# A fused two-layer encoder trunk on eight cores: tokens loaded transposed, their norm applied behind the projections, gates spread over the end of the stage

## Chip, cores and metric

The kernel runs as one program on all 8 cores of one Trainium2 chip. Each core computes 256 of the 2048 tokens by itself and talks to no other core. The metric is the device time in microseconds of the slowest core; of several runs the median counts.

## What is computed

The reference is a trunk of two layers on x of 2048 x 1024 floats. Each layer is `h + rmsnorm_post(mixer(rmsnorm_pre(h)))`. For the change only the first layer's input side matters:

```python
hn = rmsnorm(h, norm_pre[0])            # y = x * rsqrt(mean(x*x) + eps) * g
proj = hn @ w_in                        # 1024 -> 3072
q, k, v, u, gate = split(proj)          # 512, 512, 512, 512, 1024 columns
q, k = rope(q), rope(k)                 # 4 heads x 2 components x 64, halves of 32 swapped
a = diff_attention(q, k, v, lam)        # needs k and v of all 2048 tokens
b = multiscale_pool(u, pool_w, scale)   # trailing means minus the token
y = concat(a, b) * silu(gate) @ w_out
```

The second layer is windowed attention on the core's own tokens and a halo of 64.

## The kernel before

A core holds a window of 336 own tokens (16 for pooling, 64 of halo, 256 own) and needs keys and values of the other 1792 too, which it computes itself. The work stands in blocks that end with a barrier of all engines: `input_projection`, `attention_and_pooling`, `layer0_output`, `layer1`. The change is in the first, and in the way it hands over to the second.

**Arithmetic.** Each projection is done in three passes of rounded operands (hi x hi, hi x lo, lo x hi), so a step is 8 slices of 128 input channels by 3 passes, 24 matmuls into one PSUM bank. Weights come as pieces of 128 x 1024 (512 KB). ScalarE rounds a piece (hi, line 414), VectorE or GpSimd subtracts it from the raw piece (lo, line 403).

**Tokens before.** `tiles` are up to 128 tokens by 1024 channels, three of the own window and two for each of seven other blocks of 256. For each, ScalarE takes the sum of squares, Ln and Exp (lines 419 to 424), VectorE scales the tile by this and by the gain (line 519), TensorE transposes it in 8 matmuls into side banks (`turn`, line 631), ScalarE rounds the result (line 430), VectorE subtracts (line 527). In the stream a tile's `turn` stands behind the matmuls of the second and fourth key step of the block before.

**Order.** `steps` is written out: 4 pooling projections (u), 4 of queries (q), then for each of 8 blocks 4 key steps of 256 columns and 2 value steps of 512, then 8 gates. Every engine goes through this list in its own program. Step i uses bank i % 4 and stage buffer i % 4. Pieces of weights are split two own steps ahead, in `split_at`.

**Behind a step.** Queries and keys are rotated: VectorE multiplies the bank by cos (line 606) and four strips of 32 rows by sin (line 609), GpSimd adds (line 498) into the stage buffer, ScalarE rounds (line 440), GpSimd subtracts (line 504), and SyncE stores both to DRAM (lines 326, 330). Values, u and gates are copied by ScalarE (line 468), gates with SiLU; values and gates are stored, u stays in SBUF. ScalarE waits for the older store out of the same buffer before it overwrites it.

**Layout of keys in DRAM.** `k` is (4 heads, 2 components, 2 parts, 64 rows, 2048), so one store goes to a target of 2 x 64 x 256. `load_keys` (line 129) reads one half of a head's keys, 1 MB, in one DMA whose outer dimension is 128.

**Hand-over.** SyncE issues nearly every DMA, in order. In the last gates it loads keys of head 0, halo queries, queries, keys of head 1 and values of head 0; then the block ends. In the next block it waits until the gates are stored, then loads `pool_w` (line 773), values, weights. TensorE's order there is written out too: scores of the halo, scores of the first main unit, two pooling matmuls (line 1045, they wait for `pool_w`), then further scores. Scores of the halo are line 986, of the main units lines 992 and 996.

Of the kernel before, what the change touches and what calls it, by code (L numbers as in the profile page):

```python
# [19 lines left out]
F32 = mybir.dt.float32  # L20
# [5 lines left out]
CORES = 8  # L26
# [122 lines left out]
def input_projection(nc, c, a, d):  # L149

    tiles = [(0, TAIL + HALO, OWN_BUFFER, 0)]
    tiles += [(TAIL + HALO + r, P, OWN_BUFFER, TAIL + HALO + r) for r in range(0, OWN, P)]
    own_tiles = len(tiles)  # L160
    for b in range(1, CORES):
        tiles += [(WIN + (b - 1) * OWN + r, P, b % 2, r) for r in range(0, OWN, P)]

    before_gates = [*range(N_Q, N_Q + N_U), *range(N_Q)]
    steps = [("own", g) for g in before_gates]
# [4 lines left out]
    first_gate_step = len(steps)  # L170
    steps += [("own", g) for g in range(N_Q + N_U, OWN_PIECES)]
    own_step = {step[1]: i for i, step in enumerate(steps) if step[0] == "own"}
    turn_after = {first_step[b - 1] + 1 + 2 * n: own_tiles + 2 * (b - 1) + n for b in range(1, CORES) for n in range(OWN // P)}
    turned_after = {t: i for i, t in turn_after.items()}

    def tiles_before(b):

        return own_tiles + b * (OWN // P)


    own_order = [step[1] for step in steps if step[0] == "own"]
    split_at = {i: [own_order[i + RINGS]] if i + RINGS < len(before_gates) else [] for i in range(len(before_gates))}
    beforehand = own_order[:RINGS] + [K_PIECE, K_PIECE + 1]
    for i, piece in enumerate(range(K_PIECE + 2, PIECES)):
        split_at[i].append(piece)
    for n, g in enumerate(own_order[len(before_gates):]):
        split_at[first_gate_step + n - RINGS if n >= RINGS else first_gate_step - 4 + 2 * n] = [g]
    order = beforehand + [piece for i in sorted(split_at) for piece in split_at[i]]
    place = {piece: n for n, piece in enumerate(order)}

    def pool_splits(piece):

        return piece >= V_PIECE


    splits_with = {piece: sum(pool_splits(other) == pool_splits(piece) for other in order[:n + 1])
                   for piece, n in place.items()}
# [5 lines left out]
    def ropes(i):  # L203
        return steps[i][0] == "k" or (steps[i][0] == "own" and steps[i][1] < N_Q)

    ropes_before = [sum(ropes(j) for j in range(i)) for i in range(len(steps) + 1)]
    NX, RAWS, STAGES = 3, 4, 4
    FIRST_GATE = N_Q + N_U
    with ExitStack() as ctx:
# [6 lines left out]
        w_hi = [sb(f"w_hi{r}", [P, KT, P], F32R) for r in range(RINGS)]  # L216
        w_lo = [sb(f"w_lo{r}", [P, KT, P], F32R) for r in range(RINGS)]
        hn_hi = [sb(f"hn_hi{r}", [P, KT, n], F32R) for r, n in enumerate((OWN, OWN, WIN))]
        hn_lo = [sb(f"hn_lo{r}", [P, KT, n], F32R) for r, n in enumerate((OWN, OWN, WIN))]
        x = [sb(f"x{r}", [P, DM]) for r in range(NX)]  # L220
        gain, junk = sb("gain", [P, DM]), sb("junk", [P, DM])

        stage = [sb(f"stage{r}", [P, BANK], F32R) for r in range(STAGES)]
        rounded = [sb(f"rounded{r}", [P, QN], F32R) for r in range(2)]
        direct = [sb(f"direct{r}", [P, QN]) for r in range(2)]
        rotated = [sb(f"rotated{r}", [P, QN]) for r in range(2)]
        cos = [sb(f"cos{r}", [P, QN]) for r in range(2)]
        sin = [sb(f"sin{r}", [P, QN]) for r in range(2)]
        n_tiles = len(tiles)
        ss, ln, rstd = sb("ss", [P, n_tiles]), sb("ln", [P, n_tiles]), sb("rstd", [P, n_tiles])  # L230

        x_loaded, w_loaded = c.sems("in0_x_loaded", NX), c.sems("in0_w_loaded", RAWS)
        gain_loaded, tables = c.sem("in0_gain_loaded"), c.sems("in0_tables_loaded", 2)
        w_hi_ready, w_lo_ready = c.sem("in0_w_hi_ready"), c.sem("in0_w_lo_ready")
        squared, logged, rstd_ready = c.sem("in0_squared"), c.sem("in0_logged"), c.sem("in0_rstd_ready")
        scaled, turned = c.sem("in0_scaled"), c.sem("in0_turned")
        tile_hi, tile_lo = c.sem("in0_tile_hi"), c.sem("in0_tile_lo")
        product, rotations = c.sem("in0_product"), c.sem("in0_rotations")
        roped, copied = c.sem("in0_roped"), c.sem("in0_copied")
        rounded_ready, rest_ready = c.sem("in0_rounded_ready"), c.sem("in0_rest_ready")  # L240

# [8 lines left out]
        chained, w_pool_ready = c.sem("in0_chained"), c.sem("in0_w_pool_ready")  # L250
        difference_steps = [first_step[n + 1] + HEADS for n in range(N_U)]
        stored, rounded_stored = c.sems("in0_stored", STAGES), c.sems("in0_rounded_stored", 2)
        block = ctx.enter_context(nc.Block())

        def side_bank(t, half):

            return c.bank[half if t == own_tiles - 1 else 4 + 2 * (t % 2) + half]

        def tokens_of(i):

            if steps[i][0] == "own":
                first = 0 if N_Q <= steps[i][1] < N_Q + N_U else TAIL
                return OWN_BUFFER, slice(first, WIN), WIN - first
# [1720 lines left out]
```

## Time and profile before

| | |
|---|---|
| median of 3 runs | 622.55 us (621.79 to 623.05) |
| profiled execution, slowest core, span | 624.3 us |
| spans of the 8 cores | 607.6 to 624.3 us |
| TensorE matmul busy | 535.3 us, 86% |
| weight load busy | 467.0 us, 75% |
| VectorE, ScalarE, GpSimd busy | 57%, 44%, 26% |
| DMA | 81.21 MB, mean 130 GB/s |

The profiled execution's time is told as its span, from the first to the last instruction of the slowest core; it is 1.75 us above the median of the runs. A row of the trace has start and duration in us, then engine, line, operation, output and inputs; in brackets stands how long the engine had been idle and what released it. PE is TensorE, PEld its weight loads, DVE VectorE, ACT ScalarE, POOL GpSimd, SPq SyncE's queue of DMA issues. PEclk is the granted clock as a share of 2.4 GHz.

### The profile page before, as it was taken

The numbers are of one execution on the slowest core, as the hardware profiler recorded it, in microseconds if no ns is written. First come the engines' busy times: TensorE is split into PE (matmuls) and PEld (weight loads), VectorE is DVE, ScalarE is ACT, GpSimd is POOL, SyncE is SP. The second block draws the span as 40 slices with busy tenths as digits, with TensorE's granted clock in tenths as the row PEclk, the third lists the DMA queues.
The fourth block names the chain that finished last, engine by engine and source line by source line (L and its number), as shares of the span: only waits on it lengthen the run. The fifth ranks groups of instructions, "written<-read, shape, count | busy, mean of one in ns | idle before, by whom it ended". The sixth has DMA issues, their size and how long they took to land. (4 is left out here: it accounts for less than half of the span.)

```text
span 624.3 us, 8494 instructions; the slowest of 8 cores (607.6 to 624.3 us)
## 1 busy us (share of the span) xinstructions
PE 535.3 (86%) x3088; PEld 467.0 (75%) x3088; DVE 357.4 (57%) x700; ACT 274.7 (44%) x653; POOL 163.9 (26%) x204
## 2 busy tenths in 40 slices
PE   1898999899898989965775989999798879799895
PEld 1788898888898889855773767777576569699674
DVE  2656853627456473411214876777543669967773
ACT  4553231322233131131223885868642654466652
POOL 1036303122030321310001553443410105652101
PEclk9999999898999999978786999999798888999798
DMA  8788241414153321326998301420194116663041
GB/s 216 225 267 289 90 129 67 147 50 149 48 150 80 120 89 47 99 78 186 216 236 282 136 2 44 160 68 15 44 312 158 34 67 177 177 207 102 35 134 68
DMA packets 48267, 81.21 MB, mean 130 GB/s; under 512 B 6482, under 2 KB 33234, under 8 KB 48226
## 3 DMA queue, kind: packets, MB, share of 16 engines
q1 hardware_dynamic: 48226, 80.67, 42.0%
q8 instruction: 25, 0.41, 0.3%
q14 instruction: 16, 0.13, 0.1%
HBM read 61.98 MB, written 16.25 MB: 125 GB/s over the span
## 5 line engine op out<-in xcount | busy, mean ns | idle before, releaser
L665 PE MATMUL bank<-in_hn_hi,stock 128*128 128x256 f32 x512 | 98.7, 291 | 0.0
L665 PEld LDWEIGHTS bank<-in_hn_hi,stock 128*128 128x128 f32 x512 | 84.0, 199 | 0.3
L440 ACT ACTIVATE in_rounded<-in_stage 128x256 fp32r<-128x256 f32 (+1 forms) x36 | 15.2, 423 | 147.3 <-DMA k<-in_rounded 80.2
L665 PE MATMUL bank<-stock,in_hn_hi 128*128 128x512 f32 x256 | 79.7, 392 | 0.0
L665 PE MATMUL bank<-in_hn_lo,stock 128*128 128x256 f32 x256 | 74.2, 290 | 0.0
L895 DVE TENSOR_REDUCE da_neg_max<-bank 128x1 f32<-128x512 f32 (+1 forms) x96 | 51.1, 573 | 38.5 <-PE bank L996 18.0
L665 PE MATMUL bank<-in_hn_hi,in_w_hi 128*128 128x320 f32 (+1 forms) x128 | 45.7, 357 | 20.1 <-DVE in_w_lo L403 17.5
L609 DVE SCALAR_TENSOR_TENSOR in_rotated<-bank,in_sin 32x256 f32<-32x256 f32 (+1 forms) x144 | 61.6, 428 | 1.9
L498 POOL TENSOR_TENSOR in_stage<-in_direct,in_rotated 128x256 f32<-128x256 f32 (+1 forms) x36 | 28.0, 778 | 109.3 <-DVE in_rotated L609 64.6
L665 PEld LDWEIGHTS bank<-stock,in_hn_hi 128*128 128x128 f32 x256 | 47.5, 188 | 9.6
L403 DVE TENSOR_TENSOR in_w_lo<-in_w_raw,in_w_hi 128x1024 fp32r<-128x1024 f32 x16 | 20.4, 1272 | 56.1 <-ACT in_w_hi L414 56.0
L665 PEld LDWEIGHTS bank<-in_hn_lo,stock 128*128 128x128 f32 x256 | 51.0, 199 | 0.3
L519 DVE SCALAR_TENSOR_TENSOR in_x<-in_x,in_rstd,in_gain 128x1024 f32<-128x1024 f32 (+1 forms) x17 | 21.8, 1284 | 50.9 <-ACT in_rstd L424 43.3
L665 PE MATMUL bank<-stock,in_hn_lo 128*128 128x512 f32 x128 | 49.9, 390 | 0.0
L831 ACT ACTIVATE da_first<-bank,da_neg_max 128x512 f32<-128x512 f32 (+2 forms) x56 | 34.4, 621 | 32.5 <-DVE da_neg_max L895 32.2
L100 PE MATMUL bank<-hn_hi,stock 128*128 128x256 f32 (+1 forms) x144 | 44.2, 307 | 3.5 <-PEq L1077 1.8
L665 PEld LDWEIGHTS bank<-in_hn_hi,in_w_hi 128*128 128x128 f32 x128 | 28.4, 222 | 22.7 <-DVE in_w_lo L403 19.7
L665 PE MATMUL bank<-in_hn_lo,in_w_hi 128*128 128x320 f32 (+1 forms) x128 | 44.6, 348 | 0.0
L665 PE MATMUL bank<-in_hn_hi,in_w_lo 128*128 128x320 f32 (+1 forms) x128 | 44.2, 346 | 0.0
L101 PE MATMUL bank<-hn_lo,stock 128*128 128x256 f32 (+1 forms) x144 | 43.2, 300 | 0.0
L102 PE MATMUL bank<-hn_hi,stock 128*128 128x256 f32 (+1 forms) x144 | 43.1, 299 | 0.0
L631 PE MATMUL bank<-ident,in_x 128*128 128x128 f32 (+1 forms) x136 | 20.9, 305 | 25.3 <-DVE in_x L519 25.3
(225 smaller groups left out, 1285.0 us busy)
## 6 DMA issues: line engine op xcount, KB each, us to landing
in_w_raw<-in_w_in SPq DMA_DIRECT2D x24, 512.0 KB, 6.1
raw<-in_w_in SPq DMA_DIRECT2D x18, 512.0 KB, 4.7
in_x<-in_x SPq DMA_DIRECT2D x16, 512.0 KB, 9.2
stock<-k SPq DMA_DIRECT2D x8, 1024.0 KB, 9.4
k<-in_rounded SPq DMA_DIRECT2D x32, 128.0 KB
k<-in_stage SPq DMA_DIRECT2D x32, 128.0 KB
v<-in_stage SPq DMA_DIRECT2D x16, 256.0 KB
raw<-in_ab_w_out SPq DMA_DIRECT2D x8, 512.0 KB, 5.7
```

The costliest lines, as they stand in the source:

```text
L100: pe.matmul(bank, c.w_hi[:, r, cols], c.hn1_hi[:, k, tok], start=(k == 0), stop=False)
L101: pe.matmul(bank, c.w_hi[:, r, cols], c.hn1_lo[:, k, tok], start=False, stop=False)
L102: last = pe.matmul(bank, c.w_lo[:, r, cols], c.hn1_hi[:, k, tok], start=False, stop=(k == KT - 1))
L403: eng.tensor_tensor(split_target(piece, 1), w_raw[place[piece] % RAWS][:], split_target(piece, 0).bitcast(F32), ALU.subtract).then_inc(rea ...
L440: act.activation(rounded[r % 2][:, 0:n], stage[i % STAGES][:, 0:n].bitcast(F32), ACT.Copy).then_inc(rounded_ready, 1)
L498: pool.tensor_tensor(stage[i % STAGES][:, 0:n].bitcast(F32), direct[r % 2][:, 0:n], rotated[r % 2][:, 0:n], ALU.add).then_inc(roped, 1)
L519: dve.scalar_tensor_tensor(x[t % NX][rows], x[t % NX][rows], rstd[rows, t:t + 1], gain[rows], ALU.mult, ALU.mult).then_inc(scaled, 1)
L609: rot = dve.scalar_tensor_tensor(rotated[r % 2][dst:dst + 32, 0:n], bank[src:src + 32, 0:n], factor, sin[ring][src:src + 32, col:col + n], ...
L631: tr = pe.transpose(side_bank(t, k // 4)[:, (k % 4) * P:(k % 4) * P + rows], x[t % NX][0:rows, k * P:(k + 1) * P], c.ident[0:rows, 0:rows])
L665: mm = pe.matmul(bank, still, moving, start=(k == 0 and n_pass == 0), stop=(k == KT - 1 and n_pass == 2))
L831: e = act.activation(probs(u, m)[:, at:at + keys], s_bank[s % 4][:, inside:inside + keys], ACT.Exp, bias=neg_max[u % 2][:, m, span:span + ...
L895: top = dve.tensor_reduce(neg_max[u % 2][:, m, span:span + 1], s_bank[s % 4][:, inside:inside + keys], AX.X, ALU.max, negate=True)
```

## The change

- Tokens come from the host transposed, in chunks of 256 channels (two slices) for all tokens of a block: 4 chunks for a block instead of 2 tiles. No transposition, no side banks. ScalarE makes hi as the chunk times the gain (a per-partition scale), VectorE lo in one instruction.
- The norm's factor is no longer in the tokens. ScalarE squares each chunk, GpSimd adds the squares over the chunks, TensorE sums over partitions by a matmul with ones (`spread`) which leaves the sum in all rows; ScalarE makes the root. For queries and keys VectorE multiplies the cos and sin tables by it; for u and gates it multiplies the bank; for values TensorE turns it into a column (`columns`) and ScalarE's copy scales by it.
- Columns of q and k are permuted on the host (`halves_first`), so the rotation is two instructions of 64 rows instead of four of 32.
- Keys lie in DRAM as (4 heads, 2 parts, 128 rows, 2048) in that order; stores are to 128 rows. Loads must undo the permutation: one DMA per component. Query stores undo it too, two DMAs for each part.
- Order: gates 0 to 3 alternate with the key steps of the last block, gates 4 to 7 stand behind its values. A gate is multiplied by VectorE, then SiLU by ScalarE in the stage buffer. Rounded buffers are three instead of two. Loads for the next block are issued in larger groups.
- The first weight comes in two halves, and the first step begins with the first chunk.
- The block of attention merges some semaphores and waits for keys by 32 instead of 16.

The core of the diff:

```diff
 def load_keys(sp, c, d, g, half):
-    sp.dma_start(c.k_stack[g % 2][:, :, cols].bitcast(F32), d["k"][g].rearrange("m r p t -> (r p) m t")[:, :, cols]
-                 ).then_inc(c.k_loaded[g % 2][half], 16)
+    by_component = d["k"][g].rearrange("r (h m p) t -> m (r h) p t", h=2, m=2)
+    for m in range(2):
+        sp.dma_start(c.k_stack[g % 2][:, m, cols].bitcast(F32), by_component[m][:, :, cols]).then_inc(...)
...
-    for b in range(CORES):
+    for b in range(LAST):
         first_step.append(len(steps))
         steps += [("k", b, g) for g in range(HEADS)] + [("v", b, t) for t in range(OWN // P)]
-    steps += [("own", g) for g in range(N_Q + N_U, OWN_PIECES)]
+    for g in range(HEADS):
+        steps += [("k", LAST, g), ("g", g)]
+    steps += [("v", LAST, t) for t in range(OWN // P)]
+    first_tail = len(steps)
+    steps += [("g", g) for g in range(HEADS, KT)]
...
+            def store_query(i):
+                hi_to, lo_to = (d[n][g].rearrange("(m h p) t -> h m p t", m=2, h=2) for n in ("q_hi", "q_lo"))
+                sp.wait_ge(rounded_ready, r + 1)
+                for h in range(2):
+                    sp.dma_start(hi_to[h], rounded[r % ROUNDS][h * HD:(h + 1) * HD, 0:QN].bitcast(F32)).then_inc(...)
+                sp.wait_ge(rest_ready, r + 1)
+                for h in range(2):
+                    sp.dma_start(lo_to[h], stage[i % STAGES][h * HD:(h + 1) * HD, 0:QN].bitcast(F32)).then_inc(...)
...
+                if i == first_tail:
+                    for r in range(ropes_before[-1], ropes_before[-1] + ROUNDS):
+                        sp.wait_ge(rounded_stored[r % ROUNDS], rounds_stored_before(r))
+                    for i_next in range(last_k + 1, last_k + 1 + STAGES):
+                        sp.wait_ge(stored[i_next % STAGES], stored_before(i_next))
+                    load_keys(sp, c, d, 0, 0)
+                    load_keys(sp, c, d, 0, 1)
+                if i == first_tail + 1:
+                    load_halo_queries(sp, c, d, 0)
+                    load_halo_queries(sp, c, d, 1)
+                    sp.wait_ge(product, first_tail)
+                    load_queries(sp, c, d, 0)
+                    load_queries(sp, c, d, 1)
+                if i == first_tail + 2:
+                    load_keys(sp, c, d, 1, 0)
+                    load_keys(sp, c, d, 1, 1)
...
+            def chunk_hi(n):
+                for j in range(2):
+                    k = 2 * part + j
+                    hi = act.activation(hn_hi[buf][:, k], xt[n % XTS][:, j, 0:tokens], ACT.Copy, scale=gain[:, k:k + 1])
+                hi.then_inc(tile_hi, 1)
+                act.activation(square[n % 2][:, :, 0:tokens], xt[n % XTS][:, :, 0:tokens], ACT.Square).then_inc(squared, 1)
+            def roots(b):
+                act.wait_ge(spread_done, b + 1)
+                act.activation(to, c.bank[4 + b % 2][:, 0:tokens], ACT.Ln, bias=c.eps[:], scale=1.0 / DM).then_inc(logged, 1)
+                act.wait_ge(logged, b + 1)
+                act.activation(to, to, ACT.Exp, scale=-0.5).then_inc(rstd_ready, 1)
...
+            def spread(b):
+                pe.wait_ge(summed, 3 * (b + 1))
+                for j in range(2):
+                    mm = pe.matmul(c.bank[4 + b % 2][:, 0:tokens], c.ones[:], square_sum[:, j, 0:tokens], start=(j == 0), stop=(j == 1))
+            def columns(b):
+                pe.wait_ge(rstd_ready, b + 1)
+                for t in range(OWN // P):
+                    mm = pe.matmul(c.bank[6 + b % 2][:, t:t + 1], rstd_of(b)[:, first + t * P:first + (t + 1) * P], c.ident[:, 0:1], ...)
+    spread_after = {1: 0} | {first_step[b - 1] + 4: b for b in range(1, CORES)}
+    columns_after = {3: 0} | {first_step[b - 1] + 5: b for b in range(1, CORES)}
...
-    shapes = {..., "k": (HEADS, 2, 2, HD, SEQ), "v": (SEQ // P, P, BANK)}
+    shapes = {..., "k": (HEADS, 2, P, SEQ), "v": (SEQ // P, P, BANK)}
```

The chunks of a block are split beside the four key steps of the block before, `spread` stands behind that block's first value step, `columns` behind its second.

## Rows read from the trace of the kernel before

**Rows 1.** Spans of the cores, with their granted clock.

```profile
core 1: 624.3 us, clock 0.937
```

**Rows 2.** Windows: busy (instructions) of PE, PEld, DVE, ACT, POOL; PEclk, DMA share, GB/s.

```profile
10.00:20.00 10.00, 5.24 (x24) 4.22 (x24) 6.44 (x9) 7.74 (x16) 0.00 (x0) 1.00 0.98 295
...
0.00:20.60 20.60, 5.24 (x24) 4.22 (x24) 8.46 (x14) 11.27 (x22) 1.69 (x14) 1.00 0.88 235
20.60:54.60 34.00, 32.16 (x192) 31.66 (x193) 20.55 (x26) 16.11 (x20) 12.77 (x7) 1.00 0.80 251
54.60:265.20 210.60, 198.16 (x1267) 180.93 (x1266) 115.91 (x240) 57.46 (x133) 49.99 (x69) 0.98 0.32 104
265.20:319.00 53.80, 38.00 (x193) 36.14 (x191) 8.57 (x7) 12.42 (x18) 2.51 (x3) 0.81 0.67 171
```

**Rows 3.** Waits of TensorE, 54 to 266 us and 265 to 322: total, times, longest.

```profile
PE bank L631 <- DVE in_x L519: 12.4, 9, 2.3
...
PE bank L665 <- DVE in_w_lo L403: 15.7, 5, 4.8
```

**Rows 4.** TensorE's timeline around a transposition and a value step, and the window behind it.

```profile
111.83 0.28 PE L665 MATMUL bank<-in_hn_lo,stock 128*128 128x256 f32 x1
111.95 0.28 PE L665 MATMUL bank<-in_hn_hi,stock 128*128 128x256 f32 x1
114.16 1.09 PE L631 MATMUL bank<-ident,in_x 128*128 128x128 f32 x8 [1.93 <-DVE in_x L519]
...
117.00:118.00 1.00, 1.00 (x7) 1.00 (x7) 0.96 (x4) 0.98 (x3) 0.00 (x0) 0.50 0.66 163
...
123.67 0.40 PE L665 MATMUL bank<-stock,in_hn_lo 128*128 128x512 f32 x1
123.91 0.62 PE L665 MATMUL bank<-stock,in_hn_hi 128*128 128x512 f32 x2
```

**Rows 5.** TensorE's timeline at the last query matmuls and the first key step.

```profile
54.50 0.31 PE L665 MATMUL bank<-in_hn_hi,in_w_lo 128*128 128x320 f32 x1
54.65 0.28 PE L665 MATMUL bank<-in_hn_hi,stock 128*128 128x256 f32 x1
```

**Rows 6.** ScalarE's timeline in the gates.

```profile
294.66 0.44 ACT L468 ACTIVATE in_stage<-bank 128x320 f32<-128x320 f32 x1 [7.94 <-DMA v<-in_stage]
```

**Rows 7.** Key stores: SyncE's queue, and DMA from 103.5 to 108 us (share).

```profile
105.06 2.55 SPq L330 DMA_DIRECT2D k<-in_stage  x1
...
q1 hardware_dynamic: 216, 0.22, 13.6%
```

**Rows 8.** Groups by form up to 275 us, and two subtractions on VectorE's timeline.

```profile
L504 POOL TENSOR_TENSOR in_stage<-in_stage,in_rounded 128x256 fp32r<-128x256 f32 x32 | 23.6, 738 | 55.6 <-ACT in_rounded L440 55.5
...
L606 DVE SCALAR_TENSOR_TENSOR in_direct<-bank,in_cos 128x256 f32<-128x256 f32 x32 | 13.5, 421 | 10.5 <-issue 6.5 <-POOL in_stage L498 3.6
...
258.78 1.75 DVE L403 TENSOR_TENSOR in_w_lo<-in_w_raw,in_w_hi 128x1024 fp32r<-128x1024 f32 x1 [4.22 <-ACT in_w_hi L414]
...
272.40 1.22 DVE L403 TENSOR_TENSOR in_w_lo<-in_w_raw,in_w_hi 128x1024 fp32r<-128x1024 f32 x1 [9.68 <-ACT in_w_hi L414]
```

**Rows 9.** TensorE's timeline in the first step.

```profile
21.38 0.48 PE L665 MATMUL bank<-in_hn_hi,in_w_lo 128*128 128x336 f32 x1
21.66 0.48 PE L665 MATMUL bank<-in_hn_hi,in_w_hi 128*128 128x336 f32 x1
```

**Rows 10.** The start of attention: SyncE's queue and TensorE's timeline.

```profile
323.89 6.88 SPq L773 DMA_DIRECT2D da_pool_w<-in_pool_w  x1
...
335.46 2.50 PE L1045 MATMUL bank<-diff,da_pool_w 128*128 128x320 f32 x4 [7.20 <-DMA da_pool_w<-in_pool_w]
```

**Rows 11.** Key loads (KB each, us to landing), the fourth head's issue, its third halo score.

```profile
stock<-k SPq DMA_DIRECT2D x8, 1024.0 KB, 9.4
...
387.12 1.83 SPq L132 DMA_DIRECT2D stock<-k  x2
...
411.01 0.47 PE L986 MATMUL bank<-stock 128*128 128x512 f32 x1
```

More of the change, by code:

```diff
@@ L149, in input_projection @@
 def input_projection(nc, c, a, d):
[L158 to L165, printed above, removed]
+    LAST = CORES - 1
+    U_STEPS, Q_STEPS, FIRST_GATE = N_U, N_Q, N_Q + N_U
@@ L174, in input_projection @@
[L174 to L187, printed above, removed]
+    first_step.append(len(steps))
@@ new lines, in input_projection, with kind, before, own_piece @@
+    for g in range(HEADS):
+        steps += [("k", LAST, g), ("g", g)]
+    last_k = len(steps) - 2
+    steps += [("v", LAST, t) for t in range(OWN // P)]
+    first_tail = len(steps)
+    steps += [("g", g) for g in range(HEADS, KT)]
+    STEPS0, s7 = len(steps), first_step[LAST]
+    def kind(i):
+        return steps[i][0]
+    def before(i, kinds):
+        return sum(kind(j) in kinds for j in range(i))
+    def own_piece(i):
+        return {"q": 0, "u": N_Q, "g": FIRST_GATE}[kind(i)] + steps[i][1]
@@ L199, in split_before @@
     def split_before(i):
         return len(beforehand) + sum(len(split_at.get(j, ())) for j in range(i))
[L203 to L208, printed above, removed]
+    CHUNKS0, XTS, STAGES, ROUNDS = KT // 2, 3, 4, 3
+    chunk_slot = {CHUNKS0 * b + n: first_step[b - 1] + n for b in range(1, CORES) for n in range(CHUNKS0)}
@@ L209, in input_projection @@
+    column_copy_at = {4: 0} | {first_step[b]: b for b in range(1, CORES)}
     with ExitStack() as ctx:
@@ L234, in input_projection @@
[L234 to L239, printed above, removed]
+        table = [sb(f"table{r}", [P, 2, QN]) for r in range(2)]
@@ L426, in turned_hi @@
[L426 to L432 removed]
+                cols = slice(0, DM) if parts(n) == 1 else slice(part * BANK, (part + 1) * BANK)
@@ L478, in _, with add_squares @@
         def _(pool):
+            def add_squares(n):
+                b, part = n // CHUNKS0, n % CHUNKS0
+                _, tokens = rows_of(b)
+                total = square_sum[:, :, 0:tokens]
+                first = square[0][:, :, 0:tokens] if part == 1 else total
+                pool.wait_ge(squared, n + 1)
+                if part == 1 and b >= 1:
+                    pool.wait_ge(spread_done, b)
+                if part >= 2:
+                    pool.wait_ge(summed, 3 * b + part - 1)
+                pool.tensor_tensor(total, first, square[n % 2][:, :, 0:tokens], ALU.add).then_inc(summed, 1)
+            pool.memset(c.ones[:], 1.0).then_inc(ident_ready, 1)
             pool.memset(c.ident[:], 0.0).then_inc(zeroed, 1)
@@ L483, in _ @@
                                pattern=[[-1, P]], channel_multiplier=1).then_inc(ident_ready, 1)
-            pool.memset(c.ones[:], 1.0)
+            for n in range(1, CHUNKS0):
+                add_squares(n)
             for mask in (c.mask_q, c.mask_k, c.mask_all, c.mask_first):
@@ L490, in _ @@
             pool.memset(c.mask_k[0:1, :].bitcast(F32), -HIDE)
-            for i in range(len(steps)):
+            for i in range(STEPS0):
                 if ropes(i):
```

574 lines of the change are left out of this document (330 added, 244 removed).

## The prediction

> **What bounds the kernel now.** I read the cores first. The slowest is core 1 with a span of 624.3 us [rows 1]; the profiled execution is thus 1.75 us above the median of the runs, 622.55 us. Sums below are differences on this span, and are then taken off the median. Next, busy time by stage [rows 2]. The change touches almost only what lies before 335.5 us. Before 20.6 us TensorE does nothing but transposes; until 54.6 us it does the eight own projections in front of the blocks; until 265.2 us the eight blocks of tokens; until 319.0 us eight gates; and some 16 us later the attention stage really starts.
>
> The blocks take 210.6 us, 26.3 us each, with TensorE busy for 94% [rows 2]: TensorE sets the pace. What it loses there stands in its waits: 12.4 us for the scaled tile that a transposition needs [rows 3]. A look at one of these [rows 4]: the last projection matmul starts at 111.95, the transposes at 114.16, and after them the granted clock is 0.50, that is the 1.2 GHz level. So each wait costs itself and a slow stretch behind it. Unhindered, matmuls of 256 columns start 0.12 us apart and those of 512 about 0.23 us (123.67 to 123.91) [rows 4]. A key step of 24 is 2.9 us, a value step 5.5 us, and a block of four and two would be 22.5 us.
>
> The gates take 53.8 us [rows 2], and eight steps of 24 matmuls at the 0.147 us of 320 columns (54.50 to 54.65 [rows 5]) would be 28.2 us. Of the rest, 15.7 us are waits for a split weight [rows 3]. ScalarE splits that weight only behind the gate it copies, and that copy waits for an older store out of the same stage buffer, 7.94 us in one case [rows 6]. Those stores are narrow: while keys are stored the core moves 48 GB/s, in 13.6% of the sixteen DMA engines' time [rows 7], the share of two engines, 24 GB/s each (0.22 MB in a stretch of 4.5 us). Their target's outermost dimension is 2 (the halves m) by 64 by 256. One such store holds SyncE's queue for 2.55 us: 131 KB, so 51 GB/s, or 25 each.
>
> **The change, part by part.**
>
> *Front.* Three norms, scales, transpositions and copies go; the tokens come as four chunks and the first step starts as they land. Ahead of the last chunk lie 2.4 MB (four chunks of 0.34 MB, two weights of 0.5 MB). At the 235 GB/s of the first 20.6 us [rows 2] this lands at 10 to 13 us. A copy and a subtraction per chunk follow (some 1 us each by the 0.42 us of 256 columns [rows 8], two instructions of 336), then six matmuls at the cold pace of 0.28 us [rows 9]. The first step ends at about 17 us. The second goes partly at the cold pace, 5.5 us; then two summing matmuls, 1.2 us; two more u steps, 7.4 us; four q steps, 14.1 us; column work, 0.5 us. The blocks start at 46 us instead of 54.65 [rows 5]: **8.6 us gained**, bounds 3 (weights late) and 12.
>
> *Blocks.* Gone are the transposes (two tiles of 0.85 us a block), their waits and the slow stretches. New on TensorE: two fp32 matmuls with ones over 256 columns and two of one column. Four fp32 matmuls of 320 columns took 2.50 us [rows 10], so two of 256 are 1.0 us; by the 0.106 us pace of a 128-column transposition (114.16 to 115.01 for eight, [rows 4]) they would be 0.4. I take the former, the nearer operation, and 0.4 us for the column pair: 23.9 us a block. Seven such and one of 22.5 are 189.8 against 210.6: **20.8 us gained**.
> The other engines stay below 23.9 us. VectorE per block: rotations 4 x 3 x 0.42 = 5.0 (two instructions of 64 rows take the place of four of 32; each costs by its columns), chunk rests 8 x 0.42 = 3.4, table scaling 0.8, differences up to 2.5: 11.7. GpSimd: 8 x 0.74 = 5.9 [rows 8] and three sums of squares of 512 columns, at most 1.5 each: 10.4. ScalarE: chunks 4 x 1.4, rest 4: 9.7. Key stores now go to 128 rows and should use all engines: well below 1 us each.
> The query stores become four narrow ones per step (outermost 2 again). At 41 KB per engine and 25 GB/s each is 1.6 us, 6.6 us a step against 3.5 us of TensorE. They end near 65 us, behind the first block's key products. What waits is the addition on GpSimd, the copy of the first values (ready at 62.7) by some 3 us, and the key load queued behind; TensorE needs that bank only at 75 us. Cost nothing; without that slack, up to 7 us.
>
> *Gates.* Four alternate with the last keys, four end the stage. Their weights are split two steps ahead, and the stores that held ScalarE are short: 28.2 us instead of 53.8, **25.6 us gained**. The last gate would end at 46 + 189.8 + 28.2 = 264 us instead of 319.0.
>
> *Loads behind the gates.* Here the change turns against itself. The keys now lie with their 64 rows of a component in two pieces of 32, so each load is two DMAs whose source is 4 by 32 by 1024. By the pattern of [rows 7] (outermost 2, two engines) I expect four engines, some 100 GB/s: 512 KB takes 5.2 us, where 1 MB landed in 9.4 us together with its queue before [rows 11]. Keys of heads 0 and 1 are eight such: 42 us on four engines, and all other transfers have a sixteenth of their bytes on each of those. Call T the start of the fourth gate from the end, 264 - 14.1 = 250. Key loads start at T - 5 (after the store of the first value step). Behind and between them go halo and own queries 2.5 MB, 6.5 us; four gate stores and a value store, 2; values 1 MB, 2.7; pool_w 0.7: 54 us, so pool_w lands near T + 49, with two hand-overs of 1 us T + 51 = 301 us. TensorE cannot pass the pooling matmuls without it, as it now waits there for 7.20 us until 335.46 [rows 10]; SyncE cannot leave the block before it has handed the loads over (it was held for 6.88 us by such a queue [rows 10]). Last gate to pooling was 16.5 us and becomes 37: **20.5 us lost**.
> The Trainium skill's page "DMA: Bandwidth & Descriptors", in its section on why a DMA increments its semaphore by 16, says that the engines used are the largest number up to 16 that divides both sides' slowest dimension. That is four here; the trace agrees for 2, by the 13.6%.
> Later keys: the fourth head's were issued at 387.12, and their second half is needed at 411.01 [rows 11]. Four loads of 5.2 us behind 1 MB of values land at 412: **1.5 us lost**. The third head's have more time.
>
> *Sum.* 8.6 + 20.8 + 25.6 - 20.5 - 1.5 = 33.0 us off the span: 591 us; off the median, 590 us. Merged semaphores in attention cost nothing.
>
> **Rivals.**
> (B) *Wide key loads.* If a load of 4 by 32 rows spreads over all sixteen engines, the 8.7 MB behind T - 5 need 29 us at the 295 GB/s of 10 to 20 us [rows 2], pool_w lands at T + 26, and last gate to pooling is 12 us. 55 + 4.5 = 59.5 us off: 563 us. For it: both sides have 128 rows. Against it: so have the stores of [rows 7].
> (C) *The sums of squares are late.* TensorE waits once a block for GpSimd's last sum, which follows the last key's rotation by some 4 us, while the value step that covers it is 5.5 us. If it is 3.5 us later, each block pays 2 us and the slow stretch of 1.6 us, as in [rows 4]: 7 x 3.6 = 25 us, 615 us. For it: a subtraction of 1024 columns on VectorE took 1.75 us beside GpSimd's additions instead of 1.22 [rows 8]. The Trainium skill's page "SBUF — State Buffer", in its section on SBUF's two sides, has an exclusive lock between a VectorE operation with two SBUF inputs and a GpSimd operation that reads SBUF; by these two rows (1.75 against 1.22) the trace agrees. Against it: VectorE and GpSimd one after the other are 22.1 us, still below 23.9.
> (D) *Slower than before: key loads on two engines' worth.* If these loads run at the 48 GB/s of the stores, keys of heads 0 and 1 need 87 us, pooling starts 45 us later than forecast, and the fourth head's keys (44 us from 391) come 24 us late where the forecast has 1.5: 590 + 45 + 22 = 657 us. It turns slower below about 65 GB/s. For it: 48 GB/s is the only narrow rate that the trace shows. Against it: 4 is not 2.
> (E) The first two gains are eaten by late weights and by an order of queues I misread: no change.
>
> **Numbers.** Forecast 65% (590; own range 575 to 603, from the bounds of the front, of the summing matmuls and a landing 8 us earlier or later), B 15% (563), C 12% (615, less where only some blocks wait), D 5% (657), E 3%. The range 560 to 608 takes in B and the lighter part of C. A measurement tells 0.2% (1.2 us) from no change: faster 0.92, same 0.03, slower 0.05.
>
> **What would show it.** Right: first projection matmul before 9 us; no PE idle above 1 us and no half clock between 50 and 240 us; a block of 24 us; key stores below 1 us at SyncE; gates without waits for w_lo; a stretch of 20 us or more with DMA share near 0.25 and about 100 GB/s behind the last gates, and TensorE idle there until pool_w. Wrong: that stretch at 295 GB/s (B) or 48 (D); PE waits for square_sum (C); waits of TensorE for weights before 60 us.

## The result, and the profile after

The median of the changed kernel is **644.07 us** (643.0 to 645.2, 4 runs) beside 622.8 us (621.79 to 623.31, 4 runs) of the kernel before: ratio 1.0326, 95% interval 1.0286 to 1.0365. It is 3.3% slower, where 590 us were forecast. In some executions of the kernels below, cores of one die have a lower granted clock and are slower: medians are over all executions of a kernel, ratios and their intervals over those that are free of it, and stretches are read, where not said otherwise, from cores that are free of it. The slowest core's span:

```profile
core 1: 642.5 us, clock 0.923
```

Core 1 is the slowest in the profiled execution, as before [rows 1]. Its stages, with the columns of [rows 2], cut at TensorE's own marks: first projection matmul (8.7), first block (50.6), second block (101.9), last block (248.5), end of the last gate (299.3), pooling (349.4). The last row is a stretch within.

```profile
0.00:8.70 8.70, 0.00 (x0) 0.03 (x1) 1.88 (x6) 3.60 (x5) 0.84 (x7) 1.00 0.63 136
8.70:50.60 41.90, 35.74 (x201) 34.18 (x202) 25.11 (x31) 18.61 (x27) 9.42 (x13) 1.00 0.64 205
50.60:101.90 51.30, 28.32 (x154) 24.47 (x153) 17.55 (x38) 13.26 (x27) 20.72 (x19) 0.77 0.46 149
101.90:248.50 146.60, 143.38 (x914) 129.87 (x913) 92.89 (x150) 57.95 (x129) 66.00 (x66) 1.00 0.40 119
248.50:299.30 50.80, 50.80 (x338) 48.66 (x337) 15.77 (x25) 14.05 (x22) 11.90 (x10) 1.00 0.31 102
299.30:349.40 50.10, 7.00 (x22) 5.03 (x21) 4.14 (x10) 4.81 (x12) 0.00 (x0) 0.59 0.60 149
...
286.00:300.00 14.00, 13.32 (x91) 13.05 (x90) 1.48 (x3) 1.41 (x3) 1.17 (x2) 1.00 0.33 123
```

Two rows leap out: the first block, 51.3 us with TensorE busy for 28.3 and the clock at 0.77, and the stretch behind the last gate, 50.1 us for 7.0 us of work. Between them TensorE is hardly ever idle (busy for 194.2 of the 197.4 us from the second block to the last gate). Set beside the same marks of before, in us of core 1:

| stretch | before | after | change | forecast change |
|---|---|---|---|---|
| up to block 0 | 54.6 | 50.6 | -4.1 | -8.6 |
| block 0 | 27.6 | 51.3 | +23.7 | -3.7 |
| blocks 1 to 6 | 160.5 | 146.6 | -13.9 | -17.1 |
| last block and gates | 76.3 | 50.8 | -25.5 | -25.6 |
| last gate to pooling | 16.5 | 50.1 | +33.6 | +20.5 |
| pooling to the last matmul | 282.0 | 286.4 | +4.4 | +1.5 |

The changes add up to +18.2, which is the difference of the two spans (642.5 - 624.3). The forecast changes add up to -33.0. Of the 51.2 us between them, 27.4 are block 0 and 13.1 the stretch behind the gates.

**Block 0.** Of its 51.3 us TensorE is idle for 23.0, and its matmuls take 28.3 us at the lower clock, where the later blocks need 24.0. TensorE's waits up to 105 us, and from 105 to 300 us:

```profile
PE bank L806 <- DVE in_hn_lo L628: 14.9, 4, 8.7
PE bank L806 <- DVE stock L468: 12.4, 1, 12.4
PE bank L763 <- POOL in_square_sum L580: 10.6, 1, 10.6
...
PE bank L763 <- POOL in_square_sum L580: 3.2, 1, 3.2
```

The two long ones, 12.4 and 10.6 us, are in block 0. The first is a wait for the lo half of a value weight, the second for the sum of squares of the next block. Where each ended, on TensorE's timeline, then ScalarE's timeline of the same time:

```profile
74.40 1.19 PE L806 MATMUL bank<-stock,in_hn_hi 128*128 128x512 f32 x2 [12.37 <-DVE stock L468]
...
93.27 2.08 PE L763 MATMUL bank<-in_square_sum,ones 128*128 128x256 f32 x4 [10.61 <-POOL in_square_sum L580]
```

```profile
61.52 0.47 ACT L522 ACTIVATE in_rounded<-in_stage 128x320 fp32r<-128x320 f32 x1 [5.16 <-DMA q_hi<-in_rounded]
...
70.10 0.42 ACT L522 ACTIVATE in_rounded<-in_stage 128x256 fp32r<-128x256 f32 x1 [5.85 <-DMA q_hi<-in_rounded]
70.43 0.89 ACT L492 ACTIVATE in_hn_hi<-in_xt,in_gain 128x256 fp32r<-128x256 f32 x2
...
71.74 1.04 ACT L481 ACTIVATE stock<-in_w_raw 128x1024 fp32r<-128x1024 f32 x1
78.00 0.42 ACT L522 ACTIVATE in_rounded<-in_stage 128x256 fp32r<-128x256 f32 x1 [5.21 <-DMA q_hi<-in_rounded]
...
87.15 0.42 ACT L522 ACTIVATE in_rounded<-in_stage 128x256 fp32r<-128x256 f32 x1 [7.42 <-DMA q_hi<-in_rounded]
...
88.27 0.61 ACT L497 ACTIVATE in_square<-in_xt 128x512 f32<-128x512 f32 x1
```

Read it backwards. TensorE started at 74.40 behind VectorE's subtraction, which followed ScalarE's split at 71.74, which stands in ScalarE's program behind the rounding at 70.10, and that had waited 5.85 us for a store of `q_hi` out of the same rounded buffer. TensorE started at 93.27 behind the sum of squares, which needs the square at 88.27, which stands behind the rounding at 87.15 and its 7.42 us. Four such waits make 23.6 us on ScalarE. GpSimd stands still at the same time, for the other half of the same stores: its additions write the stage buffers that `q_lo` is stored from. Its waits from 50 to 100 us:

```profile
POOL in_stage L602 <- DMA q_lo<-in_stage: 22.6, 4, 6.6
```

The addition comes ahead of the rounding, but the rounding is the last to be released: for the one at 70.10 the addition had started at 64.89 and took 0.72 us. The stores at SyncE:

```profile
58.96 2.36 SPq L375 DMA_DIRECT2D q_hi<-in_rounded  x2
61.37 4.14 SPq L379 DMA_DIRECT2D q_lo<-in_stage  x2
...
75.48 2.51 SPq L375 DMA_DIRECT2D q_hi<-in_rounded  x2
78.04 3.92 SPq L379 DMA_DIRECT2D q_lo<-in_stage  x2
```

The four stores of a query step hold SyncE for 5.8 to 6.5 us in three of the four steps (2.5 us in the first); in the kernel before, the two stores of a step took 0.8 to 1.5 us of it. The data rate in 40 slices of 66 to 70 us; in the first 17 of them the query stores stand alone:

```profile
GB/s 33 56 46 49 51 51 51 51 51 51 51 38 51 51 51 38 51 92 92 133 133 92 256 379 202 379 379 215 407 379 420 379 461 461 338 174 215 38 51 51
```

It settles at 51 GB/s there, which is also the rate of the key stores of before [rows 7].

**Behind the gates.** SyncE's queue, then DMA from 286 to 300 us, then TensorE, VectorE and ScalarE:

```profile
281.46 4.60 SPq L134 DMA_DIRECT2D stock<-k  x4
286.10 6.15 SPq L398 DMA_DIRECT2D v<-in_stage  x1
292.30 4.16 SPq L117 DMA_DIRECT2D stock<-q_hi  x2
...
310.94 11.30 SPq L134 DMA_DIRECT2D stock<-k  x4
322.29 8.43 SPq L398 DMA_DIRECT2D gate<-in_stage  x3
330.89 1.09 SPq L138 DMA_DIRECT2D stock<-v  x1
345.27 0.39 SPq L916 DMA_DIRECT2D da_pool_w<-in_pool_w  x1
```

```profile
GB/s 94 105 105 105 94 105 94 117 105 105 94 105 117 105 82 82 94 117 82 298 386 170 82 94 125 162 157 138 108 126 96 106 159 131 132 116 117 94 105 118
...
q1 hardware_dynamic: 888, 1.71, 32.8%
```

```profile
332.64 0.77 PE L1129 MATMUL bank<-stock 128*128 128x512 f32 x1 [33.32 <-PEq L232]
347.06 0.77 PE L1135 MATMUL bank<-stock 128*128 128x512 f32 x1 [9.51 <-ACT da_first L974]
349.38 2.50 PE L1188 MATMUL bank<-diff,da_pool_w 128*128 128x320 f32 x4 [0.28 <-DMA da_pool_w<-in_pool_w]
...
345.41 2.22 DVE L1038 TENSOR_REDUCE da_neg_max<-bank 128x1 f32<-128x512 f32 x4 [37.60 <-DMA gate<-in_stage]
...
346.13 0.69 ACT L974 ACTIVATE da_first<-bank,da_neg_max 128x512 f32<-128x512 f32 x1 [12.40 <-DVE da_neg_max L1038]
```

A load of keys runs at 105 GB/s, which would be four engines at 26 each. All other issues stand behind them in SyncE's queue: a value store, normally half a microsecond, holds it for 6.15 us, the three gate stores for 8.43. TensorE is idle for 33.32 us, since the block can't end before SyncE is through (332). The second stop is the gate stores. Handed over by 330.7, they land only at some 345 us, and in the new block two engines wait for them by program: SyncE before it issues `pool_w` (345.27), and VectorE before its first maximum (345.41). ScalarE waits for that maximum and TensorE for ScalarE (9.51 us); for `pool_w` itself it waits 0.28 us.

### The profile page after: what moved, and what is told of

It reads as the page before. It is cut to its first block and busy times, and to the rows that moved or that the text cites. A ratio compares the mean times of both kernels' runs of the same rounds, so it can differ in the third digit from the quotient of the medians.

```text
span 642.5 us, 8449 instructions; the slowest of 8 cores (629.4 to 642.5 us)
## 1 busy us (share of the span) xinstructions
PE 519.6 (81%) x3016; PEld 450.5 (70%) x3016; DVE 355.8 (55%) x664; ACT 284.6 (44%) x668; POOL 206.2 (32%) x226
## 5 line engine op out<-in xcount | busy, mean ns | idle before, releaser
L806 PE MATMUL bank<-in_hn_hi,stock 128*128 128x256 f32 (+2 forms) x608 | 121.1, 296 | 14.9 <-DVE in_hn_lo L628 14.9
L806 PEld LDWEIGHTS bank<-in_hn_hi,stock 128*128 128x128 f32 x608 | 99.8, 196 | 16.1 <-issue 16.0
L806 PE MATMUL bank<-stock,in_hn_hi 128*128 128x512 f32 x256 | 83.3, 407 | 12.4 <-DVE stock L468 12.4
L806 PE MATMUL bank<-in_hn_lo,stock 128*128 128x256 f32 (+2 forms) x304 | 89.3, 294 | 0.0
L1038 DVE TENSOR_REDUCE da_neg_max<-bank 128x1 f32<-128x512 f32 (+1 forms) x96 | 50.7, 573 | 63.1 <-DMA gate<-in_stage 37.6
L628 DVE SCALAR_TENSOR_TENSOR in_hn_lo<-in_xt,in_gain,in_hn_hi 128x256 fp32r<-128x256 f32 (+1 forms) x64 | 49.4, 811 | 25.0 <-ACT in_hn_hi L492 24.3
L699 DVE SCALAR_TENSOR_TENSOR in_direct<-bank,in_table 128x256 f32<-128x256 f32 (+1 forms) x36 | 15.5, 432 | 56.1 <-PE bank L806 46.7
L1135 PE MATMUL bank<-stock 128*128 128x512 f32 (+1 forms) x64 | 30.1, 471 | 12.8 <-ACT da_first L974 12.7
L946 POOL TENSOR_SCALAR da_second<-da_second,da_weight 128x512 f32<-128x512 f32 (+2 forms) x40 | 25.7, 661 | 45.5 <-DVE da_weight L1070 45.5
L1129 PE MATMUL bank<-stock 128*128 128x512 f32 (+1 forms) x16 | 8.0, 497 | 37.4 <-PEq L232 33.3
L946 POOL TENSOR_SCALAR da_first<-da_first,da_weight 128x512 f32<-128x512 f32 (+1 forms) x16 | 9.9, 640 | 79.5 <-DVE da_weight L1070 79.5
L550 ACT ACTIVATE in_stage<-bank,in_rstd_column 128x512 f32<-128x512 f32 x16 | 11.0, 687 | 51.7 <-PE bank L806 51.7
L608 POOL TENSOR_TENSOR in_stage<-in_stage,in_rounded 128x256 fp32r<-128x256 f32 (+1 forms) x36 | 32.3, 897 | 2.2 <-ACT in_rounded L522 2.1
```

The costliest lines, as they stand in the source:

```text
L608: pool.tensor_tensor(whole, whole.bitcast(F32), rounded[r % ROUNDS][:, 0:n].bitcast(F32), ALU.subtract).then_inc(rest_ready, 1)
L628: lo = dve.scalar_tensor_tensor(hn_lo[buf][:, k], xt[n % XTS][:, j, 0:tokens], gain[:, k:k + 1], hn_hi[buf][:, k].bitcast(F32), ALU.mult, ...
L699: dve.scalar_tensor_tensor(direct[r % 2][:, 0:n], bank[:, 0:n], factor, cos, ALU.mult, ALU.mult)
L806: mm = pe.matmul(bank, still, moving, start=(k == 0 and n_pass == 0), stop=(k == KT - 1 and n_pass == 2))
L946: last = pool.tensor_scalar(block_of, block_of, weight[u % 2][:, m, span:span + 1], 1.0, ALU.mult, ALU.mult)
L1038: top = dve.tensor_reduce(neg_max[u % 2][:, m, span:span + 1], s_bank[s % 4][:, inside:inside + keys], AX.X, ALU.max, negate=True)
```

## The experiments

The stretches below are read from the traces at the marks of the table, on core 1, or on core 5 where a star stands. The kernel before had medians of 624 to 626 us beside them.

| label | median, us | ratio to before | block 0 | last gate to pooling |
|---|---|---|---|---|
| the change again | 646.33 | 1.0353 (1.0296 to 1.0410) | 50.3 | 48.9 |
| query stores wide* | 642.38 | none | 34.1 | 49.7 |
| the same again | 628.25 | 1.0039 (1.0006 to 1.0071) | 35.3 | 48.0 |
| key loads wide* | 629.78 | none | 54.3 | 26.5 |
| both wide* | 611.09 | none | 35.1 | 23.4 |
| queries plain, keys wide | 601.85 | 0.9562 (0.9498 to 0.9626) | 32.1 | 28.1 |
| and keys of head 1 late | 595.27 | 0.9474 (0.9377 to 0.9570) | 32.6 | 18.7 |
| only keys of head 1 late | 634.45 | 1.0104 (1.0017 to 1.0191) | 50.3 | 29.5 |
| and value weights earlier | 598.33 | none | 34.5 | 20.4 |
| query stores wide, keys of head 1 late | 610.87 | 0.9765 (0.9718 to 0.9812) | 35.9 | 25.5 |
| before, key stores wide* | 607.36 | none | 30.8 | 13.2 |
| the same again | 609.02 | none | 30.8 | 18.6 |

**1. Query stores wide.** The same bytes to the same addresses in twice as many transfers, each with an outermost dimension of 32 instead of 2.

```diff
-for h in range(2):
-    sp.dma_start(hi_to[h], rounded[r % ROUNDS][h * HD:(h + 1) * HD, 0:QN]...)
+for n in range(4):
+    sp.dma_start(hi_to[n // 2, n % 2], rounded[r % ROUNDS][n * 32:(n + 1) * 32, 0:QN]...)
```

> Each narrow query store (64 rows, outermost dimension 2) is issued as two stores of 32 rows each. Theory N, narrow transfers: the 51.4 us of the first block fall to about 25, TensorE's waits for the values' weights (12.4 us) and for the sums of squares (10.6 us) vanish, and the time is 644 - 26 = 618 us. Rival O, order of work: the first block is slow because ScalarE and GpSimd have too much to do in it or because the loads for it are issued too late; then the first block keeps more than 45 us and the time stays above 638 us.

Block 0 of core 5 went from 51.7 us to 34.1, where about 25 were expected. On SyncE four issues take 1.8 to 2.3 us, where two took 2.0 to 4.1; ScalarE's waits for `q_hi` fell from 23.5 us to 10.0. TensorE's waits in 45 to 110 us, 12.9 and 10.5 us on this core in the change:

```profile
PE bank L806 <- DVE stock L468: 6.9, 1, 6.9
PE bank L763 <- POOL in_square_sum L580: 1.1, 1, 1.1
```

So both waits of block 0 hang on these stores, and of the first more than half stays. The edit widens the stores of hi and of lo alike, so it doesn't part ScalarE's waits from GpSimd's. The same kernel once more gives the size:

> The change with query stores as four transfers of 32 rows per part, once more, because in its first run the cores 0 to 3 had a lower granted clock (0.87) than cores 4 to 7 (0.92), so that its median said nothing. There core 5 had block 0 at 34 us instead of 50 to 52. If that is the whole effect: 646 - 17 = 629 us, ratio to before 1.005 to 1.015, block 0 of 32 to 36 us on every core, last gate to pooling unchanged at 48 to 51. If the earlier median of 642 was the effect: above 638.

628.25 us, ratio 1.0039 where the change again has 1.0353: 18 us less (646.33), with blocks 0 of 33 to 37 us on the eight cores and the stretch behind the gates unchanged. Nearly all of the loss against the kernel before is undone by this loop alone. The windows of block 0 and of a later block on core 1 still show a gap, 9.7 us of it without work for TensorE in block 0:

```profile
51.10:86.40 35.30, 25.58 (x153) 22.48 (x151) 23.87 (x40) 13.73 (x28) 22.51 (x20) 0.90 0.77 223
110.50:134.50 24.00, 24.00 (x154) 21.63 (x154) 16.35 (x26) 9.37 (x22) 10.86 (x11) 1.00 0.39 121
```

**2. Key loads wide.**

```diff
 for m in range(2):
-    sp.dma_start(c.k_stack[g % 2][:, m, cols]..., by_component[m][:, :, cols])
+    for n in range(4):
+        sp.dma_start(c.k_stack[g % 2][n * 32:(n + 1) * 32, m, cols]..., by_component[m][n, :, cols])
```

> Each key load (4 by 32 rows) is issued as four loads of 32 rows. Theory N: the stretches at about 100 GB/s vanish, last gate to first pooling matmul falls from 50.4 us to 12 to 18, the wait for the fourth head's keys (4.1 us) goes; 644 - 38 = 606 us. Rival O: the loads for the next block come too late and in too large groups whatever their width; last gate to pooling stays above 40 us, the time above 632 us. Rival D of the prediction (two engines' worth) would show 48 GB/s in the kernel as changed, which it did not.

Last gate to pooling fell from 49.1 us to 26.5 on core 5, and the later wait for keys (2.7 us on this core) is gone; block 0 did not get shorter (54.3 us). SyncE hands 16 of these over in 7.58 us and the value store behind them in 0.42, where 4 narrow ones and that store took 10.7 us; from 286 to 300 us the core moves 219 GB/s instead of the 123 of core 1:

```profile
286.24 7.58 SPq L135 DMA_DIRECT2D stock<-k  x16
293.87 0.42 SPq L400 DMA_DIRECT2D v<-in_stage  x1
...
324.78 0.39 SPq L918 DMA_DIRECT2D da_pool_w<-in_pool_w  x1
```

It is still 9 to 10 us more than before (17.1 us on core 5). What stays is order: head 1's keys are handed over and landed ahead of the last gate stores, the end of the block and `pool_w`.

**3. Both.**

> Both edits together. Theory N: the two gains add, as they lie 200 us apart: 580 us, about 7% below the kernel before. Rival O: above 628 us.

Block 0 35.1 us and last gate to pooling 23.4 on core 5: the two losses are independent. The time missed the 580 us expected: the stretches of core 5 give 17 and 26 us, where 26 and 38 were counted on.

**4. The kernel before, its key stores wide.** Two stores of 64 rows for one of 2 by 64, with the counts that wait for them; nothing else.

```diff
-sp.dma_start(to[0], rounded[r % 2][:, 0:n]...)
+for m in range(2):
+    sp.dma_start(to[0][m], rounded[r % 2][m * HD:(m + 1) * HD, 0:n]...)
```

> The kernel before, with each key store (2 by 64 rows) issued as two stores of 64 rows. Theory N: stores no longer hold ScalarE; the gates' waits for split weights (15.7 us) and the slow stretches behind them go, gates 53.8 to about 32 us, some of the 12.4 us of transposition waits too: 622.8 - 25 = 598 us. Rival: ScalarE's order (a weight is split behind the gate's copy) makes the waits by itself, and the stores were only what was named last: less than 3 us gained.

607.36 us (602.78 to 608.94), beside 626.29 us (621.23 to 645.6) of the kernel before on the same chip. Again:

> The kernel before with each key store as two of 64 rows, once more and for the same reason. There its median was 607.36 us, the one of before 626.29; core 5 had blocks of 24.15 us instead of 26.3 and gates of 32 us instead of 54. If stores on two engines cost the kernel before that much: 600 to 608 us, ratio 0.96 to 0.975, gates of 30 to 44 us on every core. If the difference came from the clock of that chip: above 616, ratio above 0.985.

609.02 us (595.42 to 610.72) beside 625.5 us (620.98 to 628.99). Neither has an interval, but both medians are 2.6 to 3% below. The only execution of the second in which every core was granted 0.95 of the clock or more took 595.42 us, 4.8% below. The stretches of core 5 in the first and of cores 0, 1, 4 and 5 in the second agree: blocks 1 to 7 take 24.15 us each instead of 26.3, the gates 28 to 33 us instead of 53.8. Only block 0 is longer, 30.1 to 31.0 us (27.6 on core 1 and 29.9 on core 5 of the kernel before). TensorE's waits of core 1, 50 to 320 us, beside [rows 3]:

```profile
PE bank L678 <- DVE in_w_lo L416: 4.4, 2, 3.8
PE bank L644 <- DVE in_x L532: 4.2, 1, 4.2
```

15.7 us of waits for split gate weights became 4.4, and 12.4 us of waits for the scaled tile became 4.2, though every transposition is still there. Nearly all of both gains that the change makes in the stage is thus to be had in the kernel before, by two stores for one.

**5. Queries plain, keys wide; then keys of head 1 late.** Queries go to DRAM in 128 rows, permuted as they are, in one transfer, and the loads undo the permutation in pieces of 32 rows (four for each that there was).

> Query stores go to 128 rows as they lie, one DMA each; the permutation is undone in the loads of queries and halo, in DMAs of 32 rows; key loads in DMAs of 32 rows. With both kinds split at the store, block 0 still took 35 us on core 5, as SyncE spent about 3.8 us per query step on eight issues and ScalarE waited for the stores behind them (9.6 us). Theory N with issue cost: block 0 falls to 25 to 28 us, 7 to 10 us less than with e3_both_wide at the same clock. Rival W: block 0 waits for weights because their loads are issued too late, whatever the stores; it stays above 33 us.

Block 0 took 31 to 32 us, between the two theories: TensorE waits for the lo half of a value weight for 4.6 us on core 5 and 6.2 on core 1. Then the same, with the keys of head 1 taken out of the gates:

```diff
-                if i == first_tail + 2:
-                    load_keys(sp, c, d, 1, 0)
-                    load_keys(sp, c, d, 1, 1)
...
 # in the next block, behind pool_w
+            load_keys(sp, c, d, 1, 0)
+            load_keys(sp, c, d, 1, 1)
             load_values(sp, c, d, 1)
```

> As e5, and the keys of head 1 are loaded in the attention block behind pool_w instead of ahead of the last gates' stores. Theory: last gate to pooling, 23.4 us on core 5 of e3_both_wide, falls to 9 to 13 us, because the gates' stores, values and pool_w no longer stand behind 2 MB of keys and their sixteen issues; 10 to 14 us less than e5. Rival: the stretch is set by the bytes of keys 0, queries and values; less than 4 us gained. If head 1's keys then come late, TensorE waits for them at its first halo score of head 1.

17 to 19 us instead of 25 to 28 behind the gates, a gain of 8 to 9 us where 10 to 14 were expected, and no wait for keys. This is the best version, 595.27 us, ratio 0.9474: 5.3% faster than the kernel before, 4.3 to 6.2 by the interval.

Beside run 4 that is little. At the first pooling matmul the best version stands at 293.0, 301.0, 292.9 and 298.3 us on cores 0, 1, 4 and 5, the kernel before with wide key stores at 299.0, 305.2, 297.2 and 304.5, and the kernel before itself at 335.5 on core 1. All that the rewrite does besides is worth 4 to 6 us by then.

**6. Only the order of the keys.**

> The kernel as changed with this order alone: narrow query stores and narrow key loads stay. It splits the end's loss in width and order. Theory N: 2 MB at 100 GB/s, 21 us, leave the way to pool_w, so last gate to pooling falls from 50 to 27 to 32 us, but head 1's keys then arrive some 21 us behind pool_w and TensorE waits there for up to 10 us: 15 to 22 us less than e8. Rival O (order is all): it falls to below 18 us and no wait for keys appears.

> The change as it stands, on the chip of these runs, as their base: 3.3% slower than before, as first measured, block 0 about 51 us, last gate to pooling about 50 us.

The change again gave 646.33 us, with 50.4 and 48.9 us for the two stretches. With head 1's keys late, the second is 29.5 us, as expected. By the ratios, 1.0353 and 1.0104, some 16 us come off the time, within the 15 to 22 expected (12 by the medians). It is less than the 19 us of the stretch: the narrow loads are now late themselves. TensorE's waits of core 5 behind the gates:

```profile
PE bank L1128 <- PEq L232: 16.5, 1, 16.5
PE bank L1128 <- DMA stock<-k: 6.1, 2, 5.3
```

**7. What is left of block 0.**

> Everything of the run with plain queries, wide keys and late keys of head 1 (595.27 us), and three of the four pieces of value weights split one step earlier in every engine's program (behind the third, fourth query step and the first key step instead of one later each). In that run the first block still took 31 to 32 us, and TensorE waited some 6.8 us in it for the rest (lo) of value weights. Theory W (the pieces are late because their splits stand behind waits in ScalarE's program): the wait shrinks to below 2 us, block 0 takes 24 to 27 us, and the time goes down by 4 to 8 us, to about 589. Rival X (VectorE and GpSimd hold each other up: a rest of a chunk, two instructions, took 1.4 to 2.4 us there instead of 0.88, whatever the order): the work of both is the same, block 0 stays at 30 us or above, and the time stays within 2 us of 595.

Neither theory holds in full, though the second comes nearer: 598.33 us is no gain. TensorE's waits of core 5, 46 to 120 us, first with the splits as they were, then one step earlier:

```profile
PE bank L804 <- DVE stock L466: 5.6, 1, 5.6
```

```profile
PE bank L761 <- POOL in_square_sum L578: 5.1, 1, 5.1
PE bank L804 <- DVE stock L466: 1.5, 1, 1.5
```

On core 5 the wait for weights went as W said, but a wait for the sum of squares took its place; on core 1 the first fell from 6.8 us to 4.2 only. Block 0 stayed at 33 to 34 us. The work on VectorE and GpSimd is dense there, and each slows the other. The rest of a chunk on VectorE while GpSimd subtracts a weight (the run above), and the same pair of instructions in the change, with GpSimd idle:

```profile
55.26 3.02 DVE L626 SCALAR_TENSOR_TENSOR in_hn_lo<-in_xt,in_gain,in_hn_hi 128x256 fp32r<-128x256 f32 x2 [0.96 <-ACT in_hn_hi L490]
```

```profile
62.82 0.88 DVE L628 SCALAR_TENSOR_TENSOR in_hn_lo<-in_xt,in_gain,in_hn_hi 128x256 fp32r<-128x256 f32 x2 [3.76 <-ACT in_hn_hi L492]
```

That this is what keeps the last 8 to 10 us is argued from these rows, not shown: no kernel took GpSimd's work out of block 0.

**8. Two small edits to the change.**

> The change with two edits only, both of which keep all its layouts in DRAM: query stores as four transfers of 32 rows per part instead of two of 32 by 2 by 320, and the keys of head 1 loaded behind pool_w. Alone, the first shortened block 0 from 51 to 34 us, the second shortened the stretch from the last gate to the pooling matmul from 49 to 29.5 us but put a wait for keys of 6.4 us behind it (12 us net). If both are parts of the loss and independent: block 0 33 to 35 us, last gate to pooling 28 to 31, time 646 - 17 - 12 = 617 us, ratio to before about 0.985 to 0.995. Rival: the second stretch depends on the first (earlier blocks leave the queues in another state) and the gain is 20 us or less: 626 us or above, ratio 1.00 or above.

610.87 us, ratio 0.9765, better than the 0.985 to 0.995 expected, which had counted the late keys at the 12 us of the medians. By the ratios the two single gains are 3.1 and 2.5%, and both together 5.9%: they add up within their intervals. Without a change of any layout, the loop of 32-row query stores and two lines moved turn 3.5% slower into 2.3% faster.

## Why the prediction was wrong, point by point

**The step that failed.** *Blocks*, of the query stores: "Cost nothing; without that slack, up to 7 us." Block 0 came out 27 us above the forecast, and 15 to 20 us of this are these stores (runs 1 and 5). The rest, 8 to 10 us, stays unsettled (run 7). Part of it may be as old as the kernel before, whose block 0 took 27.6 us, and 30.8 with wide key stores (run 4), beside blocks of 24.15; the forecast took block 0 for a block like the others. The price of the stores was right: 6.6 us a step were forecast, and SyncE was held for 5.8 to 6.5. Two things around it were wrong. They were to end near 65 us, but the last is issued at 78.04 and holds SyncE until 81.96, as each stands behind the older stores and behind weight loads in the one queue. And the list of those who wait (the addition on GpSimd, the copy of values, a key load) priced a wait at some 3 us, where GpSimd's additions waited 22.6 us in all, and left out the rounding on ScalarE, which waits for the store of hi out of one of three rounded buffers. Behind that rounding on the same engine stand the chunk, its square and the split of a value weight, which TensorE needs in this very block. Four waits of 5 to 7 us one after the other are more than the 12 us of slack that the text counted on. Run 1 shows that it is these stores, as it touches neither the layout nor the rest of the program; that ScalarE's waits rather than GpSimd's set the time is read from the trace.

**Front**, -8.6 forecast, -4.1 measured. Matmuls did start at 8.7 us, but three gaps of 2.83, 0.30 and 3.02 us follow within the first step, each a wait for the rest of a chunk (the row of 14.9 us above). There are three buffers for four chunks, and the fourth is issued only at 8.59 us. The forecast had the chunks ready as their bytes landed. No run took this apart.

**Blocks**, 23.9 us each forecast, 24.0 measured (blocks 1 to 5: 23.8 to 24.0; the seventh 27.2, with the 3.2 us wait for the sum of squares). The number held but not its reason: the forecast gives the 2.4 us a block to the transpositions that go. Run 4 has 24.15 us with all of them there. So most of what TensorE waited for at a transposition hung on the narrow key stores, and all that the change does inside a steady block besides widening them is worth some 0.15 us. That the total came near was luck in this part.

**Gates**, 28.2 us forecast; the last block and all gates took 50.8, forecast 50.7. The reason (ScalarE held by stores on two engines) is shown by run 4 as well, where the gates reach 28 to 33 us without being moved.

**Loads behind the gates**: the slow transfer was right, the size off: 50.1 us for a forecast of 37. The rate came out as forecast, 105 GB/s for some 100, and from 287 to 292 us 25.7% of the sixteen engines' time, the share of four. By the rule that the Trainium skill's page "DMA: Bandwidth & Descriptors" states in its section on why a DMA increments its semaphore by 16 (the largest number up to 16 that divides the slowest dimension of both sides), these loads use four engines and the query stores two; the trace agrees, with 105 and 51 GB/s, 26 each. The sum took keys as the only slow transfers, and all else as 2 to 6.5 us between them. In fact halo and own queries held SyncE from 292.3 to 310.0, so that head 1's keys began to be handed over 25 us behind the end of head 0's; and `pool_w` was issued at 345.27, when the gate stores had landed. Nor was `pool_w` what TensorE waited for: VectorE, which the forecast left out, waits for the same gate stores, and TensorE for it by way of ScalarE. Runs 2 and 6 split the loss: width alone takes 23 us off the stretch, order alone 20, and both together (with plain queries) 30.

**Fourth head's keys**, 1.5 us forecast, 4.1 measured (one wait of TensorE for `stock<-k`).

**Rivals.** B named the wide loads, and its premise holds only once the loads are written in 32-row pieces; even then the stretch is 26.5 us, not 12, for the order of the queue. C (sums of squares late) came once in the steady blocks, at 3.2 us in the seventh, near its price of 3.6; that block takes 26 to 30 us in the other versions of the change as well, and no run took it apart; in block 0 its wait of 10.6 us has another cause, the stores. D had the right sign for a wrong rate: the keys were not at 48 GB/s, but the query stores were, and no rival asked what they would hold up. The range ended at 608 us; slower than before had a chance of 0.05.

## What to carry to other kernels

A transfer's price and its effect are two questions. For each buffer that a slow store reads, name the instruction that next writes it, and then everything that stands behind this instruction on its engine; that list, not the store's end, says whether there is slack. Before work is taken off a busy engine, look at which store or load its helpers wait for: here one loop that spreads the key stores made the old kernel 2.6 to 3% faster by the medians, while the whole rewrite made it 3.3% slower. And where one queue issues all, put what the next stage waits for first ahead of what it needs later.

## What was not expected of the hardware

- Twice as many transfers of half the size can be much faster. With the dimension of 2 split, the query stores took SyncE 0.5 us each instead of 1.0 to 2.1, and block 0 became 15 to 18 us shorter. The limit was how many engines one transfer uses (51 GB/s with an outermost 2, 105 with 4, 219 on average for keys in pieces of 32 rows), not how many transfers there were.
- A slow transfer holds up those behind it on other addresses: a value store of 256 KB, which takes SyncE 0.42 us behind wide key loads, took 6.15 us behind narrow ones, and gate stores handed over by 330.7 us had landed only at 345.
- VectorE's pair of 256 columns took 0.88 us beside an idle GpSimd and 3.02 us beside a busy one. The Trainium skill's page "SBUF — State Buffer", in its section on SBUF's two sides, tells of an exclusive lock between a VectorE operation with two SBUF inputs and a GpSimd operation that reads SBUF. These rows agree: the pair began at 55.26 us and ended at 58.28, beside a subtraction on GpSimd that ran from 54.71 to 57.12.
